# Low parts of the up weights in a two-layer decoder step: by a transfer that adds, in place of VectorE

## The chip, the core and the metric

The kernel runs on one core of a Trainium2 chip. The metric is the device time of one execution in microseconds. Before the change the median of 3 runs is 1404.31 us (1402.7 to 1405.12). One further execution was profiled; all rows below come from it. ScalarE, VectorE, GpSimd (POOL in the rows), TensorE (PE) and SyncE (SP) each work through their own instruction queue in order and meet at semaphores.

## The reference, cut to what matters

One inference step for 528 prompt tokens (512 and 16 meta tokens) and 32 sample tokens, width 1024, two layers. Layer 0 mixes tokens by latent attention, layer 1 by gated linear attention; each layer ends in an MLP of width 4096:

```
def sq_relu_mlp(h, w_up, w_down):
    return jnp.square(jax.nn.relu(h @ w_up)) @ w_down

xp = xp + rmsnorm(sq_relu_mlp(rmsnorm(xp, norm_pre_mlp[i]), mlp_w_up[i], mlp_w_down[i]), norm_post_mlp[i])
```

All of it is float32. The matrices mlp_w_up (1024 x 4096) and mlp_w_down (4096 x 1024) are read from memory once a layer.

## The kernel before, in words

**High and low parts.** TensorE multiplies in a rounded 32-bit format. To keep float32 accuracy, each operand is split in a high part (rounded) and a low part (what the rounding left), and each product is three matmuls: high by high, high by low, low by high. For weights, ScalarE writes the high part w_hi by a copy that rounds, and VectorE writes the low part w_lo = w_raw - w_hi. There are 4 slots for w_hi and w_lo each, and 2 tiles w_raw into which SP loads blocks of 128 x 8 x 128 weights (512 KB, 1024 pieces of 512 B).

**The MLP of a layer.** The 4096 hidden units are worked through in quarters q = 0 to 3 of 8 up blocks k = 0 to 7. An up block is 48 matmuls into one of two pairs of PSUM banks; VectorE evicts it with relu (evict_up, L1869), ScalarE squares it (hidden_square, L1338) and rounds it (hidden_high, L1351). Quarters 0 to 2 are "crossed": their down products go by pairs of blocks in 7 products of 12 matmuls instead of 8 (pair_products), on sums and differences of weights (weight_forms on GpSimd, L887 to L903, fourth_form on VectorE) and of hidden units (t_form on VectorE, L1905 to L1929). Quarter 3 is done plainly.

**Order of a crossed quarter.** VectorE's step k is evict_up(k), the forms and low parts of hidden block k, and then the low part of a weight block: in steps 0 to 3 split_up(k + 4), in steps 4 to 6 the blocks of the first pair. ScalarE's step k is hidden_square, hidden_high, form_high (which waits for VectorE's t_form), and then the high part of the same weight block: round_up (L1311) or round_pair. During the last pair the first four up blocks of the next quarter are prepared: VectorE's pair_reads calls split_up(q + 1, s) for s = 0 to 3 between its reads of PSUM (L1982). The high part of block k needs its slot, which TensorE frees when it ends block k - 4 (slot_free, L1300), and its raw tile. TensorE starts an up block when w_split counts its weights, and, for k of 2 and more, when block k - 2 has been evicted (up_block, L2733).

**Who uses split_up.** It makes the low parts of blocks 4 to 7 of quarter 0, all of quarters 1 and 2, and 0 to 3 of quarter 3: 24 a layer, 48 in all (L1876). Other blocks go through split_block (L1552). Quarters 1 and 2 are a loop on the engines (Fori), and so are they on GpSimd.

**Queues.** SP loads a raw tile when the block that held it before is split (load_up, L784). GpSimd makes three weight forms per pair, starts the state loads and stores of layer 1's mixer, and has few other transfers.

Of the kernel before, what the change touches and what calls it, by code (L numbers as in the profile page):

```python
# [17 lines left out]
F32 = mybir.dt.float32  # L18
# [3 lines left out]
ALU = mybir.AluOpType  # L22
ACT = mybir.ActivationFunctionType
# [3 lines left out]
P = 128  # L27
D = 1024
# [99 lines left out]
CROSSED = QUARTERS - 1  # L128
Q_GROUPS, Q_ITEMS, Q_RAWS, Q_PAIRS = 24, 36, 12, 4
# [3 lines left out]
G_MLP = [G_MLA_O + 8, 0]  # L133
# [6 lines left out]
RAW, SPLIT = 2, 4  # L140
# [47 lines left out]
def raw_at(g):  # L188

    for layer in (1, 0):  # L190
        if g >= G_MLP[layer] + N_GROUPS:
            return g - (layer + 1) * (N_GROUPS - N_RAWS)
        if g >= G_MLP[layer]:
            k = g - G_MLP[layer]
            q = min(k // Q_GROUPS, CROSSED)
            return G_MLP[layer] - layer * (N_GROUPS - N_RAWS) + q * Q_RAWS + k - q * Q_GROUPS
    return g
# [8 lines left out]
def cross_group(i, s):  # L206

    return 8 + 4 * i + s


def cross_item(i):

    return 8 + 7 * i


def freed(k):

    k -= SPLIT
    if k < 0:
        return cross_item(Q_PAIRS - 1) + CROSS_LAST[k + SPLIT] - Q_ITEMS  # L220
    return k + 1 if k < 8 else cross_item((k - 8) // 4) + CROSS_LAST[k % 4]


def token_half(c, h):
# [50 lines left out]
N_GLA_CONST = C_SCAN + T  # L275
# [49 lines left out]
def trunk(nc, x_prompt, x_sample, cache_ckv, cache_kpe, state_gla, page_table, meta_tokens, norm_pre_mix,  # L325
# [5 lines left out]
    with ctx:  # L331
        def sb_in(scope, name, shape, dt=F32):
            return scope.enter_context(nc.sbuf_tensor(name, shape, dt))

        def sb(name, shape, dt=F32):
            return sb_in(ctx, name, shape, dt)

        def sem(name):
            return ctx.enter_context(nc.semaphore(name))


        cst = sb("cst", [P, N_GLA_CONST])
# [12 lines left out]
        w_raw = [sb(f"w_raw{i}", [P, DC, P]) for i in range(RAW)]  # L355
        with ExitStack() as s:
            pg_early = [sb_in(s, f"pg_ckv{i}", [P, PAGES, LORA]) for i in range(2)]
        w_hi = [sb(f"w_hi{i}", [P, DC, P], F32R) for i in range(2)]
        w_lo = [sb(f"w_lo{i}", [P, DC, P], F32R) for i in range(2)]
# [105 lines left out]
        with ExitStack() as s:  # L465
# [19 lines left out]
            with ExitStack() as s2:  # L485
                sb_in(s2, "gr_first", [P, 2 * T])
                gd_raw = sb_in(s2, "gd_raw", [P, DC, RANK])
                gd_w = sb_in(s2, "gd_w", [P, DC, RANK])
                gdT = sb_in(s2, "gdT", [RANK, T])
                wg = sb_in(s2, "wg", [RANK, GH * GK])  # L490
# [49 lines left out]
        def slot(g):  # L540
            return g % 2 if g < G_MLA_O else (g + 2) % SPLIT
# [8 lines left out]
        ident = cst[:, C_ID:C_ID + P]  # L550


        const_in = sem("const_in")
        mconst_in = sem("mconst_in")
        gain_in = sem("gain_in")
        ident_in = sem("ident_in")
# [17 lines left out]
        w_rounded = sem("w_rounded")  # L574
        w_split = sem("w_split")
# [80 lines left out]
        so_turned = sem("so_turned")  # L656
        so_placed = sem("so_placed")

        gd_in = sem("gd_in")
        turn_mm = sem("turn_mm")  # L660
        turn_read = sem("turn_read")
        pads_zeroed = sem("pads_zeroed")
        wg_in = sem("wg_in")
        gla_step = sem("gla_step")
        gla_act = sem("gla_act")
        kd_ready = sem("kd_ready")
# [29 lines left out]
        def cols(w, at):  # L696

            return w.rearrange("(c p) m -> p c m", p=P)[:, :, bass.ds(at, P)]
# [3 lines left out]

        def raw_count(g):
            return 16 * (raw_at(g) // RAW + 1)

        def pair_raws(i):
            return w_pair if i % 2 else w_raw

        def wait_pair(engine, layer, q, i, k):

            if i % 2 == 0:
                r = raw_at(G_MLP[layer]) + 8 + i
                engine.wait_ge(w_loaded[k], q * (8 * Q_RAWS) + 16 * (r // RAW + 1))
            else:
                engine.wait_ge(pair_loaded, q * 64 + 32 * (layer * CROSSED * 2 + i // 2 + 1))
# [11 lines left out]
        def _(sp):  # L727
# [56 lines left out]
            def load_up(layer, q):  # L784

                g0 = G_MLP[layer]
                for k in range(8):
                    if k < RAW and q:
                        sp.wait_ge(w_split, q * Q_GROUPS + (g0 - Q_GROUPS + cross_group(Q_PAIRS - 2, 2) + 1))
                    else:  # L790
                        sp.wait_ge(w_split, q * Q_GROUPS + (g0 + k - RAW + 1))
                    sp.dma_start(w_raw[k % RAW][:], cols(mlp_w_up[layer], q * D + k * P)).then_inc(w_loaded[k % RAW], 16)

            def load_pair(layer, q, i):

                g0 = G_MLP[layer]
                rows = mlp_w_down[layer][q * D:q * D + D, :]
                for k in range(2):
                    if i == 0:
                        sp.wait_ge(w_split, q * Q_GROUPS + (g0 + 6 + k + 1))  # L800
                    elif i == 1 and q == 0:
                        sp.wait_ge(w_split, g0 + 6 + 1)
                    else:
                        sp.wait_ge(w_split, q * Q_GROUPS + (g0 + (cross_group(i - 2, 2) if i > 1 else cross_group(Q_PAIRS - 1, 2) - Q_GROUPS) + 1))
                    sp.dma_start(pair_raws(i)[k][:], cols(rows, (2 * i + k) * P))\
                        .then_inc(pair_loaded if i % 2 else w_loaded[k], 16)
# [38 lines left out]
        def _(pool):  # L845
# [7 lines left out]
            for r, w in ((R_Q, mla_q_norm), (R_KV, mla_kv_norm), (R_GLA, gla_norm), (R_BG, gla_b_gate)):  # L853
                k = w.shape[1] // P
# [17 lines left out]
            def add_squares(n):  # L872
                for c in range(ADDED):
                    add_square(n, c)
# [12 lines left out]
            def weight_forms(layer, q, i):  # L887

                raw, raw2 = pair_raws(i)
                g = G_MLP[layer] + (cross_group(i - 1, 0) if i else cross_group(Q_PAIRS - 1, 0) - Q_GROUPS)  # L890
                later = i or not isinstance(q, int)
                wait_pair(pool, layer, q, i, 0)
                wait_pair(pool, layer, q, i, 1)
                if later:
                    pool.wait_ge(w_split, q * Q_GROUPS + (g + 1 + 1))
                    pool.wait_ge(s4_made, q * 4 + (layer * CROSSED * 4 + i))
                s1, s2 = [s_form[:, a, 0:4 * P].rearrange("p (c n) -> p c n", n=P) for a in range(2)]
                nc.gpsimd.tensor_tensor(s1, raw2[:, 0:DC:2, :], raw2[:, 1:DC:2, :], ALU.add).then_inc(s_made, 1)  # L898
                pool.wait_ge(s_made, q * 12 + (layer * CROSSED * 12 + 3 * i + 1))
                nc.gpsimd.tensor_tensor(s2, s1, raw[:, 0:DC:2, :], ALU.subtract).then_inc(s_made, 1)  # L900
                if later:
                    pool.wait_ge(w_split, q * Q_GROUPS + (g + 3 + 1))
                nc.gpsimd.tensor_tensor(s3_form[:], raw[:, 0:DC:2, :], raw2[:, 0:DC:2, :], ALU.subtract).then_inc(s_made, 1)  # L903

            def mlp(layer):

                for i in range(Q_PAIRS):
                    weight_forms(layer, 0, i)
                with pool.Fori(1, CROSSED) as q:
                    for i in range(Q_PAIRS):  # L910
                        weight_forms(layer, q, i)

            pool.wait_ge(x_placed, NT + 1)
            pool.wait_ge(x_half_placed, 1)
# [1 line left out]
            pool.dma_start(mcst[:], const[:, N_GLA_CONST:]).then_inc(mconst_in, 16)  # L916
            pool.dma_start(uk[:], uk_v).then_inc(uk_in, 16)
            pool.dma_start(uv[:], uv_v).then_inc(uv_in, 16)
            pool.dma_start(cst[:, P:N_GLA_CONST], const[:, P:N_GLA_CONST]).then_inc(const_in, 16)
            pool.wait_ge(kpe_ready, 4)  # L920
            for i in range(1, 4):
                last = nc.gpsimd.tensor_copy(kT[NOPE:QH, i, 0:NP], kT[NOPE:QH, 0, 0:NP])
# [26 lines left out]
            add_halves(0)  # L949
            mlp(0)  # L950
            pool.wait_ge(h_ready, 32)
            pool.dma_start(gd_raw[:], gla_w_in[0].rearrange("(c p) m -> p c m", p=P)[:, :, 3 * D:]).then_inc(gd_in, 16)
            pool.dma_start(wg[:], gla_w_gate[0]).then_inc(wg_in, 16)
            add_squares(N_POST_MLP0)
            add_halves(1)

# [33 lines left out]
        def _(act):  # L990
# [316 lines left out]
            def round_up(layer, q, k):  # L1307

                act.wait_ge(w_loaded[k % RAW], q * (8 * Q_RAWS) + raw_count(G_MLP[layer] + k))
                slot_free(layer, q, k)  # L1310
                nc.scalar.copy(w_hi[slot(G_MLP[layer] + k)][:], w_raw[k % RAW][:]).then_inc(w_rounded, 1)  # L1311

            def round_pair(layer, q, i, s):

# [233 lines left out]
        def _(dve):  # L1548
# [322 lines left out]

            def split_up(layer, q, k):

                w = slot(G_MLP[layer] + k)
                dve.wait_ge(w_rounded, q * Q_GROUPS + (G_MLP[layer] + k + 1))
                nc.vector.tensor_tensor(w_lo[w][:], w_raw[k % RAW][:], w_hi[w][:].bitcast(F32), ALU.subtract).then_inc(w_split, 1)  # L1876

            def split_pair(layer, q, i, s):

# [287 lines left out]
                                                          ps[:, 4 + b % 4, GV * (b // 4):GV * (b // 4) + GV], ALU.mult, ALU.add)  # L2167
                last.then_inc(st_ready, 1)

            dve.wait_ge(gd_in, 16)  # L2170
            nc.vector.tensor_tensor(gd_w[:], gd_raw[:], gain[:, R_PRE_MIX + DC:R_PRE_MIX + 2 * DC].rearrange("p (c o) -> p c o", o=1)
                                    .to_broadcast([P, DC, RANK]), ALU.mult).then_inc(tail_split, 1)
            first_items()
# [96 lines left out]
        def _(pe):  # L2270
# [582 lines left out]
            def gate(h):  # L2853
                if h == 0:
                    pe.wait_ge(blk_read, R_OF["gd"] + 1)
                    pe.wait_ge(wg_in, 16)
                pair_free(f"G{h}")
                for a in range(2):
                    last = nc.tensor.matmul(item_ps(f"G{h}")[:, a, 0:HALF], wg[:, GK * h:GK * h + GK],
                                            gdT[:, HALF * a:HALF * a + HALF], start=True, stop=True)  # L2860
                last.then_inc(blk_mm, 1)
# [199 lines left out]
```

## Time and profile before

| | |
|---|---|
| median of 3 runs | 1404.31 us |
| the profiled execution | 1399.53 us, span 1397.9 us |
| TensorE busy | 1346.0 us (96%) |
| VectorE busy | 883.5 us (63%) |
| ScalarE busy | 597.0 us (43%) |
| GpSimd busy | 217.7 us (16%) |
| moved by DMA | 120.55 MB, mean 86 GB/s |

Shares are of the span. A busy engine isn't always the one that sets the end: that is read from the chain of waits, from the idle time ahead of instructions and what ended it, and from stretches of single stages.

### The profile page before, as it was taken

The numbers are of one execution on the slowest core, as the hardware profiler recorded it, in microseconds if no ns is written. First come the engines' busy times: TensorE is split into PE (matmuls) and PEld (weight loads), VectorE is DVE, ScalarE is ACT, GpSimd is POOL, SyncE is SP. The second block draws the span as 40 slices with busy tenths as digits, with TensorE's granted clock in tenths as the row PEclk, the third lists the DMA queues.
The fourth block names the chain that finished last, engine by engine and source line by source line (L and its number), as shares of the span: only waits on it lengthen the run. The fifth ranks groups of instructions, "written<-read, shape, count | busy, mean of one in ns | idle before, by whom it ended". The sixth has DMA issues, their size and how long they took to land.

```text
span 1397.9 us, 28131 instructions
## 1 busy us (share of the span) xinstructions
PE 1346.0 (96%) x11193; PEld 1240.4 (89%) x11193; DVE 883.5 (63%) x1574; ACT 597.0 (43%) x1099; POOL 217.7 (16%) x228
## 2 busy tenths in 40 slices
PE   7999997999999999999999999999999999999997
PEld 7656665699999999999988888899999999999996
DVE  5457786437786786874366544544678678687435
ACT  5356662325533434433345433343454343443322
POOL 2220024021130230310210000001203013031011
PEclk9999998999999999999999999999999999999999
DMA  9400023231332323332314233233232333333321
GB/s 257 127 9 1 1 67 88 85 91 46 107 91 83 99 61 106 101 91 86 93 55 140 61 110 110 76 96 90 61 105 63 106 86 82 105 95 93 98 62 65
DMA packets 203921, 120.55 MB, mean 86 GB/s; under 512 B 13990, under 2 KB 199616, under 8 KB 203808
## 3 DMA queue, kind: packets, MB, share of 16 engines
q1 hardware_dynamic: 197776, 104.74, 27.0%
q0 software_dynamic: 6032, 14.24, 3.2%
q8 instruction: 78, 1.28, 0.4%
q14 instruction: 35, 0.29, 0.1%
HBM read 111.37 MB, written 7.59 MB: 85 GB/s over the span
## 4 chain that ended last, share of the span: by engine, by line
PE 77%; DVE 12%; ACT 5%; issue 4%; SPq 1%; DMA 0%; DVEq 0%; ACTq 0%
PE ps L2278 35%; PE ps L2779 16%; PE ps L2340 5%; PE ps L2752 4%; PE ps L2348 2%; PE ps L2516 2%; DVE y L1586 1%; PE ps L2497 1%; PE ps L2611 1%; PE ps L2549 1%; DVE ps L1744 1%; SPq L759 1%; PE ps L2302 1%; PE ps L2698 1%; PE ps L2532 1%
## 5 line engine op out<-in xcount | busy, mean ns | idle before, releaser
L2278 PE MATMUL ps<-act_hi,w_hi 128*128 128x280 f32 (+1 forms) x1408 | 296.3, 292 | 2.2 <-DVE act_lo L1848 0.9
L2278 PE MATMUL ps<-act_hi,w_lo 128*128 128x280 f32 (+1 forms) x1408 | 294.1, 290 | 0.0
L2278 PE MATMUL ps<-act_lo,w_hi 128*128 128x280 f32 (+1 forms) x1408 | 293.2, 289 | 0.0
L2278 PEld LDWEIGHTS ps<-act_hi,w_hi 128*128 128x128 f32 x1408 | 222.0, 188 | 8.3 <-issue 6.4
L2278 PEld LDWEIGHTS ps<-act_hi,w_lo 128*128 128x128 f32 x1408 | 222.9, 188 | 0.0
L2278 PEld LDWEIGHTS ps<-act_lo,w_hi 128*128 128x128 f32 x1408 | 221.9, 188 | 0.0
L2779 PE MATMUL ps<-h_hi,w_hi 128*128 128x280 f32 (+1 forms) x672 | 197.1, 293 | 5.5 <-DVE w_lo L1891 3.1
L2779 PE MATMUL ps<-h_lo,w_hi 128*128 128x280 f32 (+1 forms) x672 | 196.4, 292 | 0.0
L2779 PE MATMUL ps<-h_hi,w_lo 128*128 128x280 f32 (+1 forms) x672 | 196.2, 292 | 0.0
L998 ACT CAST w_hi<-w_raw 128x1024 fp32r<-128x1024 f32 x76 | 79.4, 1048 | 168.8 <-PE ps L2278 122.4
L2779 PEld LDWEIGHTS ps<-h_hi,w_hi 128*128 128x128 f32 x672 | 128.0, 190 | 7.3 <-DVE w_lo L1891 3.5
L2779 PEld LDWEIGHTS ps<-h_hi,w_lo 128*128 128x128 f32 x672 | 128.0, 190 | 0.0
L2779 PEld LDWEIGHTS ps<-h_lo,w_hi 128*128 128x128 f32 x672 | 127.9, 190 | 0.0
L1338 ACT ACTIVATE h<-relu 128x560 f32<-128x560 f32 (+1 forms) x64 | 42.6, 665 | 170.7 <-DVE relu L1869 168.5
L1552 DVE TENSOR_TENSOR w_lo<-w_raw,w_hi 128x1024 fp32r<-128x1024 f32 x76 | 92.8, 1224 | 30.3 <-ACT w_hi L998 30.3
L1982 DVE TENSOR_TENSOR y<-ps,y 128x280 f32<-128x280 f32 (+3 forms) x144 | 73.5, 518 | 29.7 <-PE ps L2779 29.0
L1311 ACT CAST w_hi<-w_raw 128x1024 fp32r<-128x1024 f32 x48 | 50.3, 1049 | 62.7 <-PE ps L2779 36.0
L1876 DVE TENSOR_TENSOR w_lo<-w_raw,w_hi 128x1024 fp32r<-128x1024 f32 x48 | 58.8, 1224 | 28.7 <-ACT w_hi L1311 28.7
L1869 DVE SCALAR_TENSOR_TENSOR relu<-ps,rstd_pre 128x560 f32<-128x560 f32 (+1 forms) x58 | 42.4, 731 | 46.7 <-PE ps L2278 46.4
L898 POOL TENSOR_TENSOR s_form<-w_raw 128x512 f32<-128x512 f32 x12 | 16.6, 1381 | 315.3 <-DMA w_raw<-in_mlp_w_down_dram 293.9
L2340 PE MATMUL ps<-act_hi,w_hi 128*128 128x280 f32 (+1 forms) x192 | 59.3, 309 | 2.7 <-DVE act_lo L1602 1.9
L1943 DVE TENSOR_TENSOR h_lo<-h,h_hi 128x280 fp32r<-128x280 f32 (+3 forms) x64 | 46.0, 718 | 22.9 <-ACT h_hi L1351 22.7
(365 smaller groups left out, 2579.0 us busy)
## 6 DMA issues: line engine op xcount, KB each, us to landing
w_raw<-in_mlp_w_up_dram SPq DMA_DIRECT2D x64, 512.0 KB, 4.1
w_raw<-in_mlp_w_down_dram SPq DMA_DIRECT2D x40, 512.0 KB, 4.2
w_pair<-in_mlp_w_down_dram SPq DMA_DIRECT2D x24, 512.0 KB, 5.5
w_raw<-in_gla_w_in_dram SPq DMA_DIRECT2D x24, 512.0 KB, 3.8
pg_ckv<-in_cache_ckv_dram SPq DMA_DIRECT2D x64, 128.0 KB, 2.4
w_raw<-in_mla_w_o_dram SPq DMA_DIRECT2D x8, 512.0 KB, 5.0
sts<-in_state_gla_dram POOLq DMA_DIRECT2D x4, 1024.0 KB, 6.6
out_dram<-sts POOLq DMA_DIRECT2D x4, 1024.0 KB, 5.2
```

The lines of the kernel that those rows point to most:

```text
L998: nc.scalar.copy(w_hi[slot(g)][:], w_raw[raw_slot(g)][:]).then_inc(w_rounded, 1)
L1311: nc.scalar.copy(w_hi[slot(G_MLP[layer] + k)][:], w_raw[k % RAW][:]).then_inc(w_rounded, 1)
L1338: nc.scalar.activation(h2[k % 2][:, t0:T], r[:, t0:T], ACT.Square).then_inc(relu_squared, 1)
L1552: nc.vector.tensor_tensor(w_lo[slot(g)][:], w_raw[raw_slot(g)][:], w_hi[slot(g)][:].bitcast(F32), ALU.subtract).then_inc(w_split, 1)
L1869: nc.vector.scalar_tensor_tensor(halves(relu[k % 2][:, t0:T]), blk_ps(G_MLP[layer] + k), 0.0, halves(rstd_pre[:, t0:T]), ALU.max, ALU.mult ...
L1876: nc.vector.tensor_tensor(w_lo[w][:], w_raw[k % RAW][:], w_hi[w][:].bitcast(F32), ALU.subtract).then_inc(w_split, 1)
L1943: nc.vector.tensor_tensor(h_lo[:, units, p, 0:n], src, h_hi[:, units, p, 0:n].bitcast(F32), ALU.subtract)\
L1982: nc.vector.tensor_tensor(dst, src, dst, ALU.add).then_inc(blk_read, 1)
L2278: last = nc.tensor.matmul(out[:, h, 0:n], w[:, c, :], a[:, c, t0 + n * h:t0 + n * h + n], start=(c == 0 and k == 0), stop=(c == DC - 1 and ...
L2340: last = nc.tensor.matmul(out, w[slot(g)][:, c, :], a[:, c, cols], start=(c == order[0] and k == 0), stop=(c == order[-1] and k == 2))
L2752: last = nc.tensor.matmul(out[:, h, :], w[slot(g)][:, c, :], a[:, token_half(c, h), c // 2, 0:out.shape[-1]], start=(c == 0 and k == 0), s ...
L2779: last = nc.tensor.matmul(out, wt[w][:, k, :], h[:, unit, p, 0:n], start=(start and p == 0 and m == 0), stop=(p == 3 and m == 2), skip_gro ...
```

## The change

In round_up ScalarE, after the rounded copy, writes the negated high part into w_lo: an activation Copy of w_raw with scale -1, rounded on its way out. The count w_rounded rises after this second pass. GpSimd (sum_up) waits for the count and issues a transfer from memory to w_lo that adds the raw weights to what is there (accum_op add). VectorE's subtraction goes; split_up waits for the transfer and raises w_split. Two semaphores w_summed take turns, by k odd or even, and a sum waits for the one before on its semaphore. On GpSimd sums 4 to 7 of a quarter stand before its weight forms, sums 0 to 3 of the next quarter after them, and its loop over quarters is written out. SP waits for w_rounded, not w_split, where the block was a summed one. To have semaphores left, const_in, gd_in and wg_in become one, gate_in.

```diff
+def summed(q, k):
+    return 0 <= k < 8 and 4 <= 8 * q + k < 8 * CROSSED + 4
...
+        def sum_count(layer, q, k):
+            return 16 * ((layer * CROSSED * 8 + q * 8 + k - 4) // 2 + 1)
...
@@ load_up (SP)
-                        sp.wait_ge(w_split, q * Q_GROUPS + (g0 + k - RAW + 1))
+                        sp.wait_ge(w_rounded if summed(q, k - RAW) else w_split, q * Q_GROUPS + (g0 + k - RAW + 1))
@@ load_pair (SP)
-                        sp.wait_ge(w_split, q * Q_GROUPS + (g0 + 6 + k + 1))
+                        sp.wait_ge(w_rounded, q * Q_GROUPS + (g0 + 6 + k + 1))
@@ GpSimd
+            def sum_up(layer, q, k):
+                g = G_MLP[layer] + q * Q_GROUPS + k
+                pool.wait_ge(w_rounded, g + 1)
+                if layer or 8 * q + k >= 6:
+                    pool.wait_ge(w_summed[k % 2], sum_count(layer, q, k) - 16)
+                pool.dma_start(w_lo[slot(g)][:], cols(mlp_w_up[layer], q * D + k * P), accum_op=ALU.add)\
+                    .then_inc(w_summed[k % 2], 16)
...
-                for i in range(Q_PAIRS):
-                    weight_forms(layer, 0, i)
-                with pool.Fori(1, CROSSED) as q:
+                for q in range(CROSSED):
+                    for k in range(4, 8):
+                        sum_up(layer, q, k)
                     for i in range(Q_PAIRS):
                         weight_forms(layer, q, i)
+                    for k in range(4):
+                        sum_up(layer, q + 1, k)
@@ round_up (ScalarE)
-                nc.scalar.copy(w_hi[slot(G_MLP[layer] + k)][:], w_raw[k % RAW][:]).then_inc(w_rounded, 1)
+                w = slot(G_MLP[layer] + k)
+                nc.scalar.copy(w_hi[w][:], w_raw[k % RAW][:])
+                nc.scalar.activation(w_lo[w][:], w_raw[k % RAW][:], ACT.Copy, scale=-1.0).then_inc(w_rounded, 1)
@@ split_up (VectorE)
-                w = slot(G_MLP[layer] + k)
-                dve.wait_ge(w_rounded, q * Q_GROUPS + (G_MLP[layer] + k + 1))
-                nc.vector.tensor_tensor(w_lo[w][:], w_raw[k % RAW][:], w_hi[w][:].bitcast(F32), ALU.subtract).then_inc(w_split, 1)
+                dve.wait_ge(w_summed[k % 2], q * 64 + sum_count(layer, 0, k))
+                dve.sem_inc(w_split, 1)
```

## Rows read from the trace of the kernel before

**Rows 1.** The page, part 4: the chain that ended last, shares by engine.
```profile
PE 77%; DVE 12%; ACT 5%; issue 4%; SPq 1%; DMA 0%; DVEq 0%; ACTq 0%
```

**Rows 2.** Windows, layer 0's quarter 1: length, busy us (instructions), granted clock, DMA share, GB/s.
```profile
core 0: us, PE busy (x) PEld busy (x) DVE busy (x) ACT busy (x) POOL busy (x), PEclk, DMA share, GB/s
440.00:533.00 93.00, 92.78 (x721) 92.55 (x720) 69.13 (x96) 37.77 (x48) 17.88 (x12) 1.00 0.32 90
```

**Rows 3.** Waits of TensorE, whole span: us in total, times, longest us.
```profile
PE ps L2779 <- DVE w_lo L1891: 3.1, 2, 1.5
...
PE ps L2779 <- DVE h_lo L1943: 1.3, 2, 1.0
```

**Rows 4.** Timeline of VectorE, layer 0's quarter 0: start, us, instruction, idle before.
```profile
355.52 0.45 DVE L1905 TENSOR_TENSOR t_form<-h 128x280 f32<-128x280 f32 x1
...
370.37 1.22 DVE L1876 TENSOR_TENSOR w_lo<-w_raw,w_hi 128x1024 fp32r<-128x1024 f32 x1
371.50 0.73 DVE L1869 SCALAR_TENSOR_TENSOR relu<-ps,rstd_pre 128x560 f32<-128x560 f32 x1
...
389.26 0.73 DVE L1869 SCALAR_TENSOR_TENSOR relu<-ps,rstd_pre 128x560 f32<-128x560 f32 x1
```

**Rows 5.** Timeline of ScalarE, same quarter, the high part of block 7.
```profile
369.29 1.04 ACT L1311 CAST w_hi<-w_raw 128x1024 fp32r<-128x1024 f32 x1
```

**Rows 6.** Timeline of VectorE, quarter 1 and the start of quarter 2.
```profile
446.10 0.74 DVE L1869 SCALAR_TENSOR_TENSOR relu<-ps,rstd_pre 128x560 f32<-128x560 f32 x1 [1.39 <-PE ps L2278]
...
452.27 0.74 DVE L1869 SCALAR_TENSOR_TENSOR relu<-ps,rstd_pre 128x560 f32<-128x560 f32 x1 [0.28 <-PE ps L2278]
...
458.44 0.74 DVE L1869 SCALAR_TENSOR_TENSOR relu<-ps,rstd_pre 128x560 f32<-128x560 f32 x1 [1.57 <-PE ps L2278]
...
464.62 0.74 DVE L1869 SCALAR_TENSOR_TENSOR relu<-ps,rstd_pre 128x560 f32<-128x560 f32 x1 [0.28 <-PE ps L2278]
...
470.79 0.74 DVE L1869 SCALAR_TENSOR_TENSOR relu<-ps,rstd_pre 128x560 f32<-128x560 f32 x1 [1.57 <-PE ps L2278]
...
483.13 0.74 DVE L1869 SCALAR_TENSOR_TENSOR relu<-ps,rstd_pre 128x560 f32<-128x560 f32 x1 [0.52 <-PE ps L2278]
...
485.79 0.73 DVE L1943 TENSOR_TENSOR h_lo<-h,h_hi 128x560 fp32r<-128x560 f32 x1
...
533.29 0.74 DVE L1869 SCALAR_TENSOR_TENSOR relu<-ps,rstd_pre 128x560 f32<-128x560 f32 x1 [0.61 <-PE ps L2278]
```

**Rows 7.** Timeline of ScalarE, last pair of quarter 1: high parts of blocks 0, 1, 3.
```profile
520.82 1.05 ACT L1311 CAST w_hi<-w_raw 128x1024 fp32r<-128x1024 f32 x1 [4.03 <-PE ps L2779]
523.92 1.05 ACT L1311 CAST w_hi<-w_raw 128x1024 fp32r<-128x1024 f32 x1 [2.05 <-PE ps L2779]
...
530.37 1.05 ACT L1311 CAST w_hi<-w_raw 128x1024 fp32r<-128x1024 f32 x1 [1.28 <-DMA w_raw<-in_mlp_w_up_dram]
```

**Rows 8.** Timeline of TensorE: the first matmuls of quarter 2's block 0.
```profile
526.83 0.42 PE L2278 MATMUL ps<-act_hi,w_hi 128*128 128x280 f32 x2
```

**Rows 9.** DMA issues: names, queue, count, KB each, median us from issue to landing.
```profile
w_raw<-in_mlp_w_up_dram SPq DMA_DIRECT2D x64, 512.0 KB, 4.1
...
sts<-in_state_gla_dram POOLq DMA_DIRECT2D x4, 1024.0 KB, 6.6
...
uv<-in_mla_w_uv_dram POOLq DMA_DIRECT2D x1, 1024.0 KB, 10.2
...
gd_raw<-in_gla_w_in_dram POOLq DMA_DIRECT2D x1, 64.0 KB, 3.1
```

**Rows 10.** Groups by line, ScalarE: busy us, mean ns, idle before.
```profile
L1097 ACT ACTIVATE x_sq<-x_tok 128x1024 f32<-128x1024 f32 x4 | 4.2, 1048 | 2.9 <-DMA x_tok<-in_x_prompt_dram 2.9
```

**Rows 11.** Groups by line, VectorE: split_up's subtractions.
```profile
L1876 DVE TENSOR_TENSOR w_lo<-w_raw,w_hi 128x1024 fp32r<-128x1024 f32 x48 | 58.8, 1224 | 28.7 <-ACT w_hi L1311 28.7
```

**Rows 12.** Windows in the attention stage, columns as in rows 2.
```profile
224.00:228.00 4.00, 1.49 (x83) 0.95 (x64) 2.93 (x6) 0.00 (x0) 2.62 (x5) 0.92 0.75 198
228.00:234.00 6.00, 5.23 (x96) 3.76 (x104) 3.19 (x4) 0.00 (x0) 1.66 (x4) 0.50 0.78 226
```

More of the change, by code:

```diff
@@ L550, in trunk @@
         ident = cst[:, C_ID:C_ID + P]
-        const_in = sem("const_in")
+        gate_in = sem("gate_in")
         mconst_in = sem("mconst_in")
@@ L657, in trunk @@
         so_placed = sem("so_placed")
-        gd_in = sem("gd_in")
+        w_summed = [sem(f"w_summed{i}") for i in range(2)]
         turn_mm = sem("turn_mm")
@@ L662, in trunk @@
         pads_zeroed = sem("pads_zeroed")
-        wg_in = sem("wg_in")
         gla_step = sem("gla_step")
@@ L890, in weight_forms @@
                 g = G_MLP[layer] + (cross_group(i - 1, 0) if i else cross_group(Q_PAIRS - 1, 0) - Q_GROUPS)
-                later = i or not isinstance(q, int)
+                later = i or q
                 wait_pair(pool, layer, q, i, 0)
@@ L918, in _ @@
             pool.dma_start(uv[:], uv_v).then_inc(uv_in, 16)
-            pool.dma_start(cst[:, P:N_GLA_CONST], const[:, P:N_GLA_CONST]).then_inc(const_in, 16)
+            pool.dma_start(cst[:, P:N_GLA_CONST], const[:, P:N_GLA_CONST]).then_inc(gate_in, 16)
             pool.wait_ge(kpe_ready, 4)
@@ L951, in _ @@
             pool.wait_ge(h_ready, 32)
-            pool.dma_start(gd_raw[:], gla_w_in[0].rearrange("(c p) m -> p c m", p=P)[:, :, 3 * D:]).then_inc(gd_in, 16)
-            pool.dma_start(wg[:], gla_w_gate[0]).then_inc(wg_in, 16)
+            pool.dma_start(gd_raw[:], gla_w_in[0].rearrange("(c p) m -> p c m", p=P)[:, :, 3 * D:]).then_inc(gate_in, 16)
+            pool.dma_start(wg[:], gla_w_gate[0]).then_inc(gate_in, 16)
             add_squares(N_POST_MLP0)
@@ L2168, in sample_states @@
                 last.then_inc(st_ready, 1)
-            dve.wait_ge(gd_in, 16)
+            dve.wait_ge(gate_in, 16 * 3)
             nc.vector.tensor_tensor(gd_w[:], gd_raw[:], gain[:, R_PRE_MIX + DC:R_PRE_MIX + 2 * DC].rearrange("p (c o) -> p c o", o=1)
@@ L2855, in gate @@
                     pe.wait_ge(blk_read, R_OF["gd"] + 1)
-                    pe.wait_ge(wg_in, 16)
+                    pe.wait_ge(gate_in, 16 * 3)
                 pair_free(f"G{h}")
```

## The prediction, made before the changed kernel was run

> **What bounds the kernel now.** I read the chain of waits first: 77% of the span is TensorE, 12% VectorE [rows 1]. Then the busy times of one whole quarter of layer 0's MLP, 440 to 533 us: TensorE is busy for 92.78 of 93.00 us at a granted clock of 1.00 (2.4 GHz), VectorE for 69, ScalarE for 38, GpSimd for 18 [rows 2]. 721 matmuls in 93 us are 0.129 us each, so an up block of 48 takes 6.17 us. Less work on VectorE can thus bring next to nothing: what the MLP loses to late weights and late hidden units is in TensorE's list of waits, 3.1 and 1.3 us [rows 3].
>
> The VectorE timeline then says how much room there is before VectorE does set the pace. In quarter 0 there is none: from 355.52 to the eviction of block 7 at 389.26 us no row of it waits for TensorE, and that is where TensorE's few waits come from [rows 4]. In quarters 1 and 2 the evictions of blocks 1 to 4 each waited 1.39, 0.28, 1.57 and 0.28 us for TensorE, 3.5 us over four steps, and those of blocks 5 and 7 1.57 and 0.52 us [rows 6]. So one step of VectorE fills its 6.17 us almost wholly, and the reason is a ring: eviction, square and rounding on ScalarE, forms on VectorE, w_hi rounded by ScalarE, w_lo by VectorE, next eviction.
>
> **The change, part by part.**
>
> *VectorE's subtraction.* 48 of 1.224 us go, 58.8 us in all [rows 11]. On the ring each is worth what passes between the end of ScalarE's w_hi and the next VectorE instruction: w_hi ends at 369.29 + 1.04 = 370.33, the next eviction starts at 371.50, so 1.17 us [rows 4, 5].
>
> *ScalarE's second pass.* 48 instructions of 128x1024 more. The nearest row is an activation of that shape, 1.048 us [rows 10], as long as the cast. I take 1.05. It stands on the ring, since the count that GpSimd waits for now rises only after it. ScalarE's load of 38 us a quarter bears it otherwise.
>
> *The transfer, L.* I call L the time from that count to the moment at which VectorE's wait is met: GpSimd's issue, the transfer, its landing. No accumulating transfer is in the trace. From below: gd_raw, which GpSimd issues in 1024 pieces as here, but of 64 B, lands in 3.1 us. From above: uv, 1 MB among other loads of GpSimd, 10.2 us. A 512 KB load of the same matrix, not summed and issued by SP, takes 4.1 us [rows 9]. The sum has to fetch 512 KB from memory and 512 KB from the tile, 1 MB read in pairs of 1024 pieces; the row nearest to that is the state load, 1 MB in 1024 pieces, 6.6 us [rows 9]. Loads of raw weights run beside it (DMA share 0.32 in rows 2), so I take L = 7.0 and keep 3.1 and 10.2 as ends.
>
> The Trainium skill, "DMA: Bandwidth & Descriptors", section "Anatomy of one DMA — SWDGE (gpsimd) path", fits such transfers as 2.0 us plus bytes over 436 GB/s: 3.2 us for 512 KB, and 4.4 us for the state load, which took 6.6 here. So the trace is slower than that page where the two can be compared; by the page the kernel would take some 1460 us.
>
> *The wait on VectorE.* split_up keeps its place at the end of a step, and VectorE works in order. While it waits for the sum of block k+4, the eviction of block k+1 stands behind it, and with it ScalarE's square, the next rounding and the next sum. The ring of each of the first four steps so trades 1.17 us for 1.05 + L. TensorE has two PSUM pairs: block k+2 can't start before block k is evicted, so after one block it stands still at the ring's pace. In the last pair of a quarter the same wait (four sums for the next quarter) stands ahead of the pair's last reads.
>
> *GpSimd.* Behind sum_up's waits stand the weight forms of pair 0. They need down weights that arrive 4 us after ScalarE frees the raw tile, and are wanted two steps later; covered. The loop there is written out; nothing is charged. Waits of SP on w_rounded free raw tiles earlier, by at most 1.2 us, and only the third and fourth loads of a quarter's end were waited for; with L = 7.0 the sums before them are later, so nothing comes of it. 48 transfers of 0.5 MB are 25 MB more at a DMA share of 0.32: charged inside L. Merged semaphores: nothing.
>
> **The sum, per layer.**
>
> Quarter 0, blocks 4 to 7: VectorE has no idle time to give, so 4 x (1.05 + L - 1.17) = 4L - 0.5 = 27.5 us. From the fifth step on VectorE is still the bound, so TensorE gets nothing back.
>
> Quarters 1 and 2, first their four blocks prepared during the last pair. ScalarE starts them at 520.82, 523.92 and, the fourth, 530.37 us [rows 7]. Sum 0 is asked for at 520.82 + 2.10 = 522.92 and lands at 529.9; sum 1 at 526.02, lands at 533.0; sum 3, rounded by 530.37 + 2.10 = 532.47, may not start before sum 1 has landed and lands at 540.0 (for L under 6.4 at 532.47 + L). Block 0's eviction, in place of 533.29 [rows 6], stands behind it: 6.7 us late. Then four steps: 4 x (L - 0.12) less the 3.5 us of waiting for TensorE that are used up: 4L - 4.0 = 24.0 us. Given back in the steps after: the 1.57 and 0.52 us of blocks 5 and 7, and 0.8 us at the first pair (h_lo of block 7 was ready at 486.52 us [rows 6]; TensorE wanted it 33 matmuls, 4.3 us, after about 483.05). So 6.7 + 24.0 - 2.9 = 27.8 us, twice 55.6.
>
> Quarter 3, prepared in the same way, has no summed block inside it, and VectorE has less to do. It pays only block 0's late weights: TensorE went on at 526.83 [rows 8], the sum is there at 529.9: 3.1 us.
>
> A layer: 27.5 + 55.6 + 3.1 = 86.2 us; layer 1 has 544 columns in place of 560 and the same pattern: 172.4 us for both. The profiled execution took 1399.5 us (1.6 of it outside the span of 1397.9), which makes 1571.9; the median shown is 4.8 us above it, so 1577 us. Each us of L weighs 4 + 2 x 6 + 1 = 17 us a layer, 34 in all: L is the forecast.
>
> **The rivals.**
>
> A. *The addition costs nothing extra in the transfer*, and L is between gd_raw's 3.1 us and 5.5. For it: a plain load takes 4.1 us. Against: both sources must be read. With 3.1 us: quarter 0 11.9; quarters 1 and 2 (2.3 + 8.4 - 2.9) x 2 = 15.6; 27.5 a layer, 1459 us. With 5.5 us: 21.5 + 39.6 + 1.6 = 62.7, 1530 us. The page cited above would have it at its lower end.
>
> B. *The transfer reads, adds and writes piece by piece*, L over 9 us. For it: nothing in the trace shows an addition; uv's 10.2 us shows that such landings occur. With 9 us: 35.5 + 79.6 + 5.1 = 120.2 a layer, 1645 us; with 10.2 us 140.6, 1686 us; with 12 us 171, 1747 us.
>
> C. *TensorE's clock falls in the gaps.* After a stretch in which TensorE was busy for 1.49 of 4 us the granted clock was 0.50 (1.2 GHz) for the next six [rows 12]. Inside the four steps that costs little, as a block at half clock (12.3 us) still fits before its eviction, which comes two steps of some 12 us later. After them it costs up to half of such six us, six times: 18 us on top of any case. It lies inside the ranges.
>
> D. *Not slower.* The sum is there when VectorE arrives, VectorE is rid of its work, and TensorE's 4.4 us of waits [rows 3] go: 1400 us. It decides at 1.05 + L below 1.17 us, in quarter 0 above all. For it: VectorE is the bound there. Against: ScalarE can't round earlier, because its own forms come from the same step, and no landing in rows 9 is under 3.1 us.
>
> **Chances.** The forecast with L of 5.5 to 9 us (1530 to 1645 us) 0.51; A 0.21; B 0.25; D 0.03. A's lower part, under 1480 us (L below 3.9), holds 0.06 and D 0.03; B above 1700 us (L above 10.6) 0.11. So 1480 to 1700. About 0.2%, 2.8 us, can be told from no change: faster 0.01, same 0.02, slower 0.97.
>
> **What would show it.** The new profile should have: the activation at about 1.05 us, 48 times; the sum's landing, which replaces L in every term; long idle times of VectorE ahead of relu and y, ended by that DMA; TensorE waiting for relu (evictions) in three quarters a layer and for the weights at a quarter's first block; spans of the MLP longer, attention and GLA unchanged. Wrong would be: a landing of 7 us with evictions still on time, or a loss that sits in pairs or outside the MLP.

## The result and the profile after

The changed kernel takes 1650.18 us (median of 4 runs), the kernel before 1404.68 us beside it: ratio 1.1756, 95% interval 1.1726 to 1.1787. It is 245 us slower; the forecast was 1577 us, the range 1480 to 1700.

The page after, parts 1 and 4: busy us and share of the span, and the chain that ended last.

```profile
PE 1415.3 (86%) x11193; PEld 1301.0 (79%) x11193; DVE 822.5 (50%) x1526; ACT 643.0 (39%) x1147; POOL 289.5 (18%) x276
...
PE 46%; issue 23%; DMA 11%; DVE 9%; ACT 5%; POOL 3%; SPq 1%; DVEq 0%; POOLq 0%; ACTq 0%
```

VectorE is rid of 61 us of work, and TensorE's share of the chain fell from 77% [rows 1] to 46%: a lighter VectorE and a longer kernel. The list of waits says who stands for whom (us in total, times, longest us), first VectorE's, then TensorE's.

```profile
DVE relu L1889 <- DMA w_lo<-in_mlp_w_up_dram: 232.5, 26, 12.6
DVE y L2001 <- DMA w_lo<-in_mlp_w_up_dram: 92.0, 16, 9.6
```

```profile
PE ps L2297 <- DVE relu L1889: 137.9, 20, 14.9
PE ps L2798 <- DVE y L2001: 44.2, 12, 7.5
PE ps L2297 <- DVEq L1895: 9.7, 2, 5.0
```

VectorE stands for the sums, with an eviction (relu) or a read of a pair's PSUM (y) behind the wait; TensorE stands for those evictions and reads. For weights, which is to say for the count that split_up raises (L1895), it stands only twice, at block 4 of quarter 0 in each layer. In [rows 3] it had waited 4.4 us for VectorE. Quarter 0 of layer 0 on VectorE's timeline, beside [rows 4]:

```profile
360.60 0.45 DVE L1924 TENSOR_TENSOR t_form<-h 128x280 f32<-128x280 f32 x1
...
371.59 0.45 DVE L1939 TENSOR_TENSOR t_form<-h,t_form 128x280 f32<-128x280 f32 x1 [9.60 <-DMA w_lo<-in_mlp_w_up_dram]
...
411.53 0.74 DVE L1889 SCALAR_TENSOR_TENSOR relu<-ps,rstd_pre 128x560 f32<-128x560 f32 x1 [12.61 <-DMA w_lo<-in_mlp_w_up_dram]
...
427.64 0.74 DVE L1889 SCALAR_TENSOR_TENSOR relu<-ps,rstd_pre 128x560 f32<-128x560 f32 x1 [0.39 <-PE ps L2297]
```

From the first form to block 4's eviction it took 50.93 us, before 15.98: 34.95 more. Quarter 1, beside [rows 6]: first the eviction of its block 0 in the kernel before, then, on the same timeline as above, the changed kernel's evictions of blocks 0, 4 and 7 and of the next quarter's block 0:

```profile
440.02 0.74 DVE L1869 SCALAR_TENSOR_TENSOR relu<-ps,rstd_pre 128x560 f32<-128x560 f32 x1 [0.69 <-PE ps L2278]
```

```profile
491.37 0.74 DVE L1889 SCALAR_TENSOR_TENSOR relu<-ps,rstd_pre 128x560 f32<-128x560 f32 x1 [5.10 <-DMA w_lo<-in_mlp_w_up_dram]
...
547.08 0.74 DVE L1889 SCALAR_TENSOR_TENSOR relu<-ps,rstd_pre 128x560 f32<-128x560 f32 x1 [12.03 <-DMA w_lo<-in_mlp_w_up_dram]
...
562.81 0.73 DVE L1889 SCALAR_TENSOR_TENSOR relu<-ps,rstd_pre 128x560 f32<-128x560 f32 x1
...
625.20 0.74 DVE L1889 SCALAR_TENSOR_TENSOR relu<-ps,rstd_pre 128x560 f32<-128x560 f32 x1 [4.09 <-DMA w_lo<-in_mlp_w_up_dram]
```

The four steps from block 0's eviction to block 4's take 55.71 us, where they took 24.6; the three after them 15.73, where they took 18.51: 2.8 us given back.

The transfer itself, among the DMA issues (names, queue, count, KB, median us to landing), answers to [rows 9]:

```profile
w_raw<-in_mlp_w_up_dram SPq DMA_DIRECT2D x64, 512.0 KB, 4.3
w_lo<-in_mlp_w_up_dram POOLq DMA_DIRECT2D x48, 512.0 KB, 7.8
```

And the place that the prediction hadn't seen, the last pair of quarter 0. On VectorE a read of PSUM stands behind the wait for sum 0; on TensorE the last of the pair's seven products waits for that read; on ScalarE the high part of block 3 waits for that product, which frees its slot:

```profile
476.86 0.45 DVE L2001 TENSOR_TENSOR y<-ps,y 128x280 f32<-128x280 f32 x1 [9.55 <-DMA w_lo<-in_mlp_w_up_dram]
```

```profile
469.63 0.29 PE L2798 MATMUL ps<-h_hi,w_lo 128*128 128x280 f32 x1
477.45 0.57 PE L2798 MATMUL ps<-h_hi,w_hi 128*128 128x280 f32 x1 [7.54 <-DVE y L2001]
```

```profile
480.69 1.05 ACT L1330 CAST w_hi<-w_raw 128x1024 fp32r<-128x1024 f32 x1 [7.07 <-PE ps L2798]
```

In the kernel before, the same matmuls waited 1.1 us for such reads in the whole execution (busy us, mean ns, then idle time and what ended it):

```profile
L2779 PE MATMUL ps<-h_hi,w_hi 128*128 128x280 f32 (+1 forms) x672 | 197.1, 293 | 5.5 <-DVE w_lo L1891 3.1 <-DVE h_lo L1943 1.3 <-DVE y L1982 1.1
```

### The profile page after: what moved, and what is told of

Its sections match the earlier page's. It is cut to its first block, busy times and chain, and to the rows that moved or that the text cites. A ratio compares the mean times of both kernels' runs of the same rounds, so it can differ in the third digit from the quotient of the medians.

```text
span 1653.8 us, 28181 instructions
## 1 busy us (share of the span) xinstructions
PE 1415.3 (86%) x11193; PEld 1301.0 (79%) x11193; DVE 822.5 (50%) x1526; ACT 643.0 (39%) x1147; POOL 289.5 (18%) x276
## 4 chain that ended last, share of the span: by engine, by line
PE 46%; issue 23%; DMA 11%; DVE 9%; ACT 5%; POOL 3%; SPq 1%; DVEq 0%; POOLq 0%; ACTq 0%
PE ps L2297 21%; DMA w_lo<-in_mlp_w_up_dram 10%; PE ps L2798 4%; PE ps L2771 4%; PE ps L2359 3%; PE ps L2367 2%; PE ps L2535 1%; POOL w_lo L918 1%; PE ps L2516 1%; PE ps L2630 1%; PE ps L2568 1%; POOL s_form L907 1%; DVE ps L1764 1%; DVE relu L1889 1%; DVE y L1606 1%
## 5 line engine op out<-in xcount | busy, mean ns | idle before, releaser
L2297 PE MATMUL ps<-act_hi,w_hi 128*128 128x280 f32 (+1 forms) x1408 | 322.5, 313 | 149.4 <-DVE relu L1889 137.9
L2297 PEld LDWEIGHTS ps<-act_hi,w_hi 128*128 128x128 f32 x1408 | 244.5, 207 | 160.2 <-DVE relu L1889 95.4
L2297 PE MATMUL ps<-act_lo,w_hi 128*128 128x280 f32 (+1 forms) x1408 | 313.3, 306 | 0.0
L2297 PE MATMUL ps<-act_hi,w_lo 128*128 128x280 f32 (+1 forms) x1408 | 311.8, 305 | 0.0
L2297 PEld LDWEIGHTS ps<-act_lo,w_hi 128*128 128x128 f32 x1408 | 243.1, 206 | 0.0
L2297 PEld LDWEIGHTS ps<-act_hi,w_lo 128*128 128x128 f32 x1408 | 241.6, 204 | 0.0
L2798 PE MATMUL ps<-h_hi,w_hi 128*128 128x280 f32 (+1 forms) x672 | 199.9, 297 | 44.3 <-DVE y L2001 44.2
L918 POOL DMA_DIRECT2D w_lo<-in_mlp_w_up_dram x48 | 74.7, 1557 | 440.7 <-ACT w_lo L1331 410.9
L1572 DVE TENSOR_TENSOR w_lo<-w_raw,w_hi 128x1024 fp32r<-128x1024 f32 x76 | 92.9, 1224 | 28.4 <-ACT w_hi L1016 28.4
L2359 PE MATMUL ps<-act_hi,w_hi 128*128 128x280 f32 (+1 forms) x192 | 59.3, 309 | 2.7 <-DVE act_lo L1622 1.9
L960 POOL DMA_DIRECT2D pg_kpe<-in_cache_kpe_dram x64 | 34.4, 538 | 147.4 <-DVE qT L1754 112.6
```

Source lines behind the costliest of these rows:

```text
L918: pool.dma_start(w_lo[slot(g)][:], cols(mlp_w_up[layer], q * D + k * P), accum_op=ALU.add)\
L1572: nc.vector.tensor_tensor(w_lo[slot(g)][:], w_raw[raw_slot(g)][:], w_hi[slot(g)][:].bitcast(F32), ALU.subtract).then_inc(w_split, 1)
L2297: last = nc.tensor.matmul(out[:, h, 0:n], w[:, c, :], a[:, c, t0 + n * h:t0 + n * h + n], start=(c == 0 and k == 0), stop=(c == DC - 1 and ...
L2359: last = nc.tensor.matmul(out, w[slot(g)][:, c, :], a[:, c, cols], start=(c == order[0] and k == 0), stop=(c == order[-1] and k == 2))
L2798: last = nc.tensor.matmul(out, wt[w][:, k, :], h[:, unit, p, 0:n], start=(start and p == 0 and m == 0), stop=(p == 3 and m == 2), skip_gro ...
```

## The experiments

Ratios are to the kernel before, run beside each, with 95% intervals. In the diffs "..." stands for lines left out.

**TensorE waits in VectorE's place (pe_waits).**

```diff
 def split_up(layer, q, k):
-    dve.wait_ge(w_summed[k % 2], q * 64 + sum_count(layer, 0, k))
     dve.sem_inc(w_split, 1)
...
 def up_block(layer, q, k):
...
     pe.wait_ge(w_split, q * Q_GROUPS + (g + 1))
+    if not isinstance(q, int) or summed(q, k):
+        pe.wait_ge(w_summed[k % 2], q * 64 + sum_count(layer, 0, k))
```

> VectorE raises its count at once and TensorE itself waits for the sum ahead of an up block; nothing else differs from the changed kernel. Theory (VectorE's in-order wait holds back evictions and the pair's reads): nearly all of the loss goes. What stays is the first block after each pair, whose sum is asked for 2.1 us after its slot is free, lands 8 to 9.5 us later and is wanted 6.0 us after the slot: 4 to 5.5 us late, six times, 24 to 33 us less the 4.4 us of waits of before: 1425 to 1435 us. Rival (the landing is late for TensorE itself, whoever relays it, or the added transfers and ScalarE's pass are what costs): over 1550 us.

Measured: 1447.58 us, 1.0312 (1.0294 to 1.0329). It loses 44 us where the changed kernel loses 245: 202 are gone with the same 48 transfers, second passes and issues. They were VectorE's standing queue. What is left is above the 1425 to 1435 us that were expected. TensorE's waits in this run (us in total, times, longest us):

```profile
PE ps L2296 <- issue: 18.9, 4, 4.8
PE ps L2296 <- DMA w_lo<-in_mlp_w_up_dram: 16.7, 4, 4.7
```

These are 8 gaps, not 6: the six first blocks, and block 4 of quarter 0 in each layer, which TensorE wants early since it has three blocks done before the ring starts. "issue" is the profile's word where it sees no releaser; those four gaps too end 0.1 us after the block's sum has landed. Each gap is dearer than its length. After the one that ends at 444.24 us (length, busy us and instructions of TensorE first, then the other engines, granted clock, DMA share, GB/s):

```profile
445.00:450.00 5.00, 5.00 (x25) 5.00 (x24) 0.00 (x0) 2.00 (x2) 1.54 (x1) 0.54 1.32 219
455.00:460.00 5.00, 5.00 (x41) 5.00 (x40) 1.84 (x4) 2.56 (x4) 1.55 (x1) 1.00 0.81 127
```

25 matmuls in 5 us at a granted clock of 0.54 (nearly all of it at 1.2 GHz), where there are 41 at 2.4 GHz: 16 x 0.122 = 2.0 us. Counted in the same way over the 8 us behind each gap, all eight lose 1.4 to 2.8 us, 17 in all. 35.6 + 17 - 4.4 = 48 us, against 43.7.

**The same transfers without the addition (plain_copy).**

```diff
-pool.dma_start(w_lo[slot(g)][:], cols(mlp_w_up[layer], q * D + k * P), accum_op=ALU.add)
+pool.dma_start(w_lo[slot(g)][:], cols(mlp_w_up[layer], q * D + k * P))
```

> The same transfers without the addition: w_lo gets the raw weights, so the low parts are left out. It measures what adding costs in the landing. If adding doubles the engines' work on a piece (theory), the landing falls from 7.8 us to about 5 and, at 34 us of the whole for each us of it, the time to about 1555 us. If the addition is free (rival A of the prediction), landing and time stay: 1650 us.

Measured: 1578.46 us, 1.1239 (1.1217 to 1.1262), between the 1555 and the 1650 us of the two cases. First its transfer among the DMA issues, then its group on GpSimd (the mean time of an issue stands second), then the same group in the changed kernel:

```profile
w_lo<-in_mlp_w_up_dram POOLq DMA_DIRECT2D x48, 512.0 KB, 5.8
```

```profile
L918 POOL DMA_DIRECT2D w_lo<-in_mlp_w_up_dram x48 | 42.3, 881 | 411.0 <-ACT w_lo L1331 405.9 <-DMA w_lo<-in_mlp_w_up_dram 5.1
```

```profile
L918 POOL DMA_DIRECT2D w_lo<-in_mlp_w_up_dram x48 | 74.7, 1557 | 440.7 <-ACT w_lo L1331 410.9 <-DMA w_lo<-in_mlp_w_up_dram 29.8
```

The addition makes the median landing 2.0 us longer, 0.7 of it in the issue. The kernel gets 71.7 us longer by it: 36 us for each us of the median, 32 by the means of the 48 landings (8.48 and 6.22 us), where the prediction said 34. It isn't free (rival A), and it isn't most of L.

**Only half of the sums (steps_only, tails_only).** steps_only leaves blocks 0 to 3 of the next quarter to VectorE, tails_only blocks 4 to 7; those blocks go without transfer and without ScalarE's second pass.

```diff
 def summed(q, k):
-    return 0 <= k < 8 and 4 <= 8 * q + k < 8 * CROSSED + 4
+    return 4 <= k < 8 and 0 <= q < CROSSED        # steps_only
+    return 0 <= k < 4 and 0 < q <= CROSSED        # tails_only
```

> Sums only for blocks 4 to 7 of quarters 0 to 2; blocks 0 to 3, prepared in the last pair, go by VectorE's subtraction again. It prices the last pair. Theory (TensorE's last product waits for a read that stands behind VectorE's wait, 7.4 us, on top of the late landings): 34 us a layer go, 68 in all, 1582 us. Rival (the prediction's term, the late eviction of block 0 alone, 6.7 + 6.7 + 3.1 us a layer): 33 us go, 1617 us.

> The other half: sums only for blocks 0 to 3 of quarters 1 to 3, prepared in the last pair; blocks 4 to 7 go by VectorE's subtraction. Theory: a pair that ends like quarter 2's (9.0 us lost, the rest given back by VectorE's free time in the steps), six times: 1459 us. Rival (late weights of one block only, 3.1 us six times): 1423 us.

Measured: steps_only 1582.70 us, 1.1282 (1.1261 to 1.1303); tails_only 1457.15 us, 1.0391 (1.037 to 1.0412). Both come out as the theory had them, and not as the prediction's term for the pair would. TensorE's longest wait in steps_only, and in tails_only:

```profile
PE ps L2303 <- DVE relu L1890: 132.1, 20, 16.5
```

```profile
PE ps L2804 <- DVE y L2007: 43.0, 11, 8.3
```

The two kinds of wait of the changed kernel, 137.9 and 44.2 us, come apart cleanly: evictions belong to the steps, reads to the last pair. The losses (179 and 53 us) sum to 232 of 245.

**Both cures together (steps_pe_waits).** steps_only with pe_waits' edit.

> As steps_only (sums for blocks 4 to 7 of quarters 0 to 2), but VectorE raises its count at once and TensorE waits for the sum itself. The two differ in who waits, not in transfers, ScalarE's passes or GpSimd's work. Theory (the loss is VectorE's queue standing): from steps_only's 1583 us down to 1405 to 1420; the one late landing is block 4 of quarter 0 (4.8 us in pe_waits, and some 2.5 us of slower clock behind it, twice), the rest comes in time, as TensorE wants a sum 18.5 us after block k's end and it is there after at most 17. Rival (transfers and second passes cost by themselves): well over 1450 us.

Measured: 1409.59 us, 1.0041 (1.0027 to 1.0055). Against steps_only it differs only in who waits: 173 us. What is left of TensorE's waits for weights is block 4 of quarter 0, twice:

```profile
PE ps L2302 <- issue: 9.7, 2, 4.9
```

**Sums that nobody waits long for (later_pe_waits).** The same with summed = 4 <= k < 8 and 1 <= q < CROSSED.

> The same, for quarters 1 and 2 alone (16 sums, 8 MB): no landing is late. Theory: a sum that nobody's queue stands for costs nothing, and VectorE's spared time brings nothing, since TensorE is the bound there: 1404 us, within 3. Rival (the added traffic or ScalarE's 16 passes hold something up): over 1412 us. Rival (VectorE's spared work is worth something): under 1399 us.

Measured: 1403.60 us, 0.9997 (0.9988 to 1.0006). 16 sums, which land after 7.7 us, about as in the changed kernel, cost nothing and bring nothing.

**ScalarE's second pass alone (second_pass).** In the kernel before:

```diff
-nc.scalar.copy(w_hi[slot(G_MLP[layer] + k)][:], w_raw[k % RAW][:]).then_inc(w_rounded, 1)
+w = slot(G_MLP[layer] + k)
+nc.scalar.copy(w_hi[w][:], w_raw[k % RAW][:])
+nc.scalar.activation(w_lo[w][:], w_raw[k % RAW][:], ACT.Copy, scale=-1.0).then_inc(w_rounded, 1)
```

> The kernel before with ScalarE's second pass alone: ScalarE writes the negated high part into w_lo, the count rises after it, and VectorE then overwrites w_lo with its subtraction as before. It prices the 1.05 us on the ring. The prediction's reckoning: in quarter 0, where VectorE has no idle time, 4 x 1.05 us a layer, 8.4 in all; in quarters 1 and 2 the 4.2 us are met by 3.5 us of waiting for TensorE, the rest given back later: 1412 to 1414 us. Rival (ScalarE, 43% busy, hides it): 1404 us.

Measured: 1417.48 us, 1.0091 (1.0073 to 1.0109). Quarter 0 of layer 0 on VectorE's timeline, from the first form to block 4's eviction:

```profile
360.55 0.45 DVE L1907 TENSOR_TENSOR t_form<-h 128x280 f32<-128x280 f32 x1
...
380.37 0.73 DVE L1871 SCALAR_TENSOR_TENSOR relu<-ps,rstd_pre 128x560 f32<-128x560 f32 x1
```

19.82 us against 15.98 [rows 4]: 3.84 a layer, 0.96 a step, so the pass does stand on the ring. Two layers make 7.7 of 13.4 us. The rest isn't in the steps of quarters 1 and 2: from the eviction of block 0 to that of block 4, quarter 1 of layer 0 took 24.53 us against 24.60. It is in the last pairs, which the expectation charged with nothing: from the eviction of block 7 to that of the next block 0, 52.76 us against 50.76 behind quarter 0, and 51.53 against 50.16 behind quarter 1. The steps after give part of it back. Both MLPs together, from the first form to the last eviction, are 14.8 us longer in the two profiles.

**A version ahead of the kernel before (without_late_sums).** steps_pe_waits with summed = 4 <= k < 8 and 6 <= 8 * q + k < 8 * CROSSED.

> As steps_pe_waits, without the sums that land late there: in quarter 0 only blocks 6 and 7, in quarters 1 and 2 blocks 4 to 7 (20 in all); the rest by VectorE's subtraction, TensorE waits for the sums itself. If the late block 4 is all that steps_pe_waits lost, and VectorE's two spared subtractions in quarter 0 take away TensorE's waits of before (4.4 us): 1400 to 1402 us, the first version ahead of the kernel before, by less than 0.3%. Rival (ScalarE's second passes stand on the ring of quarter 0 and eat the gain; TensorE waits somewhere else): 1404 us or more.

Measured: 1399.08 us, 0.9963 (0.995 to 0.9977): 5.0 us faster than the kernel before. In TensorE's list of waits the 3.1 and 1.3 us of [rows 3] are gone. The up blocks have 2.7 us of waits of their own instead, and the longest on VectorE in the pairs is now 2.2 us:

```profile
PE ps L2302 <- issue: 2.7, 2, 1.5
PE ps L2805 <- DVE y L2006: 2.2, 6, 0.6
```

From the first form to the last eviction of a layer's MLP the profiles show 312.66 us against 314.19 in layer 0 and 304.96 against 306.64 in layer 1: 3.2 of the 5.0 us. In layer 0 all of it lies in quarter 0. Where the rest comes from is not shown.

## Why the prediction was right in kind and short in size

**What bounds the kernel: right.** TensorE had nothing to win; later_pe_waits spares VectorE 16 subtractions for 0.9997. What there was to win were the 4.4 us of quarter 0. without_late_sums took these waits away and got others for them; it won 5.0 us, of which the profiles place 3.2 in the MLPs.

**The wait on VectorE: right, and shown.** The in-order wait holds back evictions: pe_waits and the pair steps_only and steps_pe_waits change nothing but who waits, and take away 202 and 173 us.

**L: mis-sized, 7.0 forecast.** Its median landing is 7.8 us, with 0.3 to 0.6 us from ScalarE's count to the issue. The nearest row was the state load, 6.6 us [rows 9]. In the four steps L was 8.9, 8.8 and 8.6 us: from 34.95 = 4L - 0.5, from 55.71 - 24.6 = 31.1 = 4L - 4.0, and from 54.95 - 24.6 in quarter 2; 8.74 on average. It is above the median landing because of one sum in four. Issues between 395 and 412 us, which answer to step 3 of quarter 0 (columns as above):

```profile
w_pair<-in_mlp_w_down_dram SPq DMA_DIRECT2D x2, 512.0 KB, 8.1
w_raw<-in_mlp_w_down_dram SPq DMA_DIRECT2D x1, 512.0 KB, 4.1
w_lo<-in_mlp_w_up_dram POOLq DMA_DIRECT2D x1, 512.0 KB, 10.9
```

The last sum of the four runs beside three loads for the first pair and takes 10.9 us. So it is in all six crossed quarters: 10.1 to 11.1 us for the last of the four, 7.2 to 7.9 for the others; without the addition (plain_copy) 8.0 to 8.6 against 5.3 to 6.2. The transfer next to these loads was charged "inside L", and too little. 1.74 us more by the prediction's own 34 are 59 of the 73 us by which it was short.

**The last pair: a term that was missing.** The prediction had block 0's eviction late by 6.7 us and in quarter 3 a late weight, 3.1 us. In fact TensorE stops inside the pair, before block 0, for 7.5 us, and ScalarE's fourth block comes late too, because its slot is freed by that same product. Measured: 13.0, 12.2 and 9.0 us in layer 0, 34.2 where the prediction's terms had 16.5 (from the eviction of block 7 to block 0's of the next quarter 63.73 against 50.76, 62.39 against 50.16; for quarter 3 63.52 against 50.09, less 4.4 given back until its block 7). The wait of pair_products for reads (read(4), read(5)) is in the code; I had named the reads behind the wait and not asked who waits for them. Beyond what the longer L puts into the prediction's own terms (5 us a layer for each us of L), this makes 9.0 us a layer, 18 in all. By the prediction's signs of being wrong it counts: part of the loss does sit in pairs, and the wait for weights at a quarter's first block, which was forecast for TensorE, doesn't show.

**Given back.** 2.8 us in quarters 1 and 2, forecast 2.9; in quarter 0 1.65, forecast nothing. Layer 0 so lost 33.3 + 41.3 + 39.8 + 9.0 = 123.4 us, forecast 86.2; layer 1, from its first form to its last eviction, 125.9. The two are 249 us in the profiles against 245 measured, so the loss sits in the MLPs. The misses in sum: 59 + 18 - 3 = 74 us. The range was drawn for L alone; that it also held the pair's missing term was luck.

**ScalarE's pass: right on the ring,** 0.96 us a step against 1.05.

**Rivals.** A is out: adding costs 2.0 us. B was half right: L is near its edge of 9 us and the time is past its 1645 us, but the last sum of four is as much later than the others without the addition, so by all that is seen it is company rather than adding piece by piece; no run takes the loads away. C is shown in pe_waits at 2.1 us a gap. Inside the four steps of quarter 1 the granted clock was 0.79, and the steps took what the ring gives, so there it cost nothing that could be seen. In the last pair it stood on the path: after the stop the granted clock was 0.50 from 477.45 to 482.00 us, and the product that frees block 3's slot took 3.2 us (477.45 to 480.69), where 12 matmuls of 0.129 us are 1.55. D is out.

**The rule of the Trainium skill.** "DMA: Bandwidth & Descriptors", section "Anatomy of one DMA — SWDGE (gpsimd) path", gives 3.2 us for 512 KB. Without the addition such a transfer took 5.8 us here, with it 7.8. The measurement decides; by the page's figure, an estimate, the loss would have come out at about a quarter of the measured one.

## What to carry to other kernels

An engine that only relays the end of a transfer to another engine must not stand in its queue for it: let the engine that needs the data wait, and the same transfers cost 3% in place of 18%. When work is taken from an engine that isn't the bound, what has to be reckoned is the time from request to delivery of what replaces it, against the time from request to need (in pe_waits 13 to 14 us for the blocks of quarter 1's steps, 4 us for its block 0), block by block. And for each instruction that a new wait holds back, ask who waits for that one in turn.

## What the runs showed of the hardware

An accumulating transfer of 512 KB in 1024 pieces took GpSimd 1.56 us to issue, a plain one 0.88. On the DMA engines the addition shows little. The GpSimd queue's page line is the same with the addition (span 1653.8 us) and without (1580.3 us; columns: packets, MB, share of 16 engines):

```profile
q0 software_dynamic: 55952, 39.41, 15.1%
```

The same share of a longer span is 249.7 us against 238.6, 11 us more for 48 transfers, or 0.23 us each; the bytes that an addition reads from its tile are not counted. That is too little for a landing that is 1.3 us longer beyond the issue, which I can't explain from these runs.

GpSimd transfers that ran beside three loads landed some 3 us later than those beside one, with the addition and without. Behind each of the eight stops of 3.7 to 4.8 us in pe_waits the granted clock fell to its lower level for a stretch, at a cost of 1.4 to 2.8 us.
